# RWKV head pairs: scores and first masks inside the fifth level, products on four 64x64 tiles

### Which function is being tuned?

```python
def step(state, inp):
    r_t, w_t, k_t, v_t, a_t, b_t = inp
    sa = jnp.einsum('bhvk,bhk->bhv', state, a_t)
    state = (state * w_t[:, :, None, :] + sa[..., None] * b_t[:, :, None, :]
             + v_t[..., None] * k_t[:, :, None, :])
    return state, jnp.einsum('bhvk,bhk->bhv', state, r_t)
```

### Which lines change?

Scores of pair i + 1 are issued inside level 5 of pair i, between its two groups of products, and the first half of their masks, the seed and its transpose ahead of the additions of level 5. For this the scores get banks 0 to 3, and a level's products banks 4 to 7. `level` is split into `factors` and `blocks`. The first group now reads one half of the partitions and writes the other; the second group cycles over all four 64x64 tiles. So that operands lie where that needs them, ScalarE copies `x` in two halves that change places, and copies the seed across (`cross`); the seed is made in `m.acc`, and GpSimd fills only that. Several steps of all engines change places. The core of the diff:

```diff
+                def factors(i, l):
...
                             for j in range(2):
                                 r = halves(j)
-                                mm = nc.tensor.matmul(m.ps[r, 6 + e, t * RC:t * RC + RC], nt(r, e, t),
+                                mm = nc.tensor.matmul(m.ps[halves(1 - j), 5 + 2 * e, t * RC:t * RC + RC], nt(r, e, t),
                                                       inv[r, i % 2, 0, e, t], start=t == 0, stop=t == TT - 1,
...
+                def blocks(i, l):
...
+                                    r, s = halves(j), halves(1 - j)
+                                    b, back = a1[s, e, t], inv[s, i % 2, 1, e, t]
+                                    if k == 0:
+                                        mm = nc.tensor.matmul(m.ps[s, 5 + 2 * e, at:at + RC], b, back, start=False,
+                                                              stop=t == TT - 1, skip_group_check=True)
+                                    else:
+                                        mm = nc.tensor.matmul(m.ps[r, 4 + 2 * e, at:at + RC], back, b, start=t == 0,
+                                                              stop=t == TT - 1, skip_group_check=True)
...
                 def reads(i):
                     pe.wait_ge(wun, 2 * i + 2)
+                    pe.wait_ge(natural, 4 * min(i + 1, PAIRS - 1) + 4)
+                    pe.wait_ge(akvx, min(i + 2, PAIRS))
...
+                scores(0)
                 for i in range(PAIRS):
+                    if i >= 1:
+                        solve(i - 1)
                     turn(i)
+                    keyed_values(i)
...
-                    scores(i)
-                    if i >= 1:
-                        solve(i - 1)
+                    factors(i, 1)
                     if following(i):
-                        pe.wait_ge(natural, 3 * i + 2)
+                        pe.wait_ge(natural, 4 * i + 3)
                         dc.lows(pe, *following(i), low_banks)
-                    keyed_values(i)
-                    level(i, 1)
+                    blocks(i, 1)
...
                     for l in range(3, LEVELS):
-                        level(i, l)
+                        factors(i, l)
+                        if l == LEVELS - 1 and i < PAIRS - 1:
+                            scores(i + 1)
+                        blocks(i, l)
...
+                    for j in range(2):
+                        nc.scalar.activation(x[halves(1 - j), i % 2, :, :, 0:DH].rearrange("p e t n -> p t e n"),
+                                             m.ps[halves(j), 0].rearrange("p (t e n) -> p t e n", t=TT, e=2), ACT.Copy)\
+                            .then_inc(natural, 1)
...
+                def cross(i):
+                    act.wait_ge(seed, i + 1)
...
+                    for j in range(2):
+                        nc.scalar.activation(inv[halves(1 - j), i % 2, 1], seeds(i)[halves(j)], ACT.Copy)\
+                            .then_inc(crossed, 1)
...
-                    naturals(i)
                     if i >= 1:
                         results(i - 1)
-                    if following(i):
-                        dc.tanhs(act, i + first, *following(i), low_banks)
+                    naturals(i)
+                    cross(i)
...
                     taking(i, 1)
                     if following(i):
+                        dc.tanhs(act, i + first, *following(i), low_banks)
                         dc.powers(act, i + first, 0)
                     taking(i, 2)
...
                     n, then = i + first, following(i)
-                    masks(i)
+                    masks(i, 1)
+                    adding(i, 1)
+                    if i >= 1:
+                        reading(i - 1)
                     if then:
                         dc.sums(dve, n, then[0])
-                    adding(i, 1)
+                    adding(i, 2)
...
-                    if i >= 1:
-                        reading(i - 1)
-                    adding(i, 2)
+                    adding(i, 3)
                     if then:
                         dc.operands(dve, n, then[1], (i + 1) % 2)
-                    adding(i, 3)
                     if i >= 1:
                         stepping(i - 1)
...
+                        if l == LEVELS - 1 and i < PAIRS - 1:
+                            masks(i + 1, 0)
                         adding(i, l)
```

More of the change, by code:

```diff
@@ L2527, in turn @@
                         pe.wait_ge(dc.pooled, 5 * (i + first))
[L2528 to L2531, removed]
                     for j, v in enumerate((dc.ar[:, 0], dc.b, dc.kd[:])):
+                        if j != 1:
+                            pe.wait_ge(masked, 4 * i + 2 + j)
                         for t in range(TT):
@@ L2537, in scores @@
                 def scores(i):
-                    if i >= 1:
-                        pe.wait_ge(added, 2 * (LEVELS - 1) * i)
+                    if i + first:
+                        pe.wait_ge(dc.ready, 3 * (i + first))
+                    if i + first:
+                        pe.wait_ge(dc.pooled, 5 * (i + first - 1) + 2)
+                    if i == 0 and first:
+                        pe.wait_ge(dc.opened, 2)
+                    if i >= 1:
+                        pe.wait_ge(natural, 4 * i)
+                        pe.wait_ge(akvx, i)
+                        pe.wait_ge(dc.opened, 2 * (i + first))
+                    if i >= 2:
+                        pe.wait_ge(readx, 2 * (i - 1))
+                        pe.wait_ge(qsx, i - 1)
+                        pe.wait_ge(ptx, i - 1)
                     for k, l in enumerate((dc.bb, dc.kb)):
@@ L2569, in level @@
                     for e in range(2):
-                        if l > 1:
+                        if done:
                             pe.wait_ge(added, done - 1 + e)
@@ L2578, in level @@
                         mm.then_inc(product, 1)
+                def blocks(i, l):
+                    done = 2 * (LEVELS - 1) * i + 2 * (l - 1)
                     if l == 1:
-                        pe.wait_ge(akvx, i + 1)
+                        pe.wait_ge(crossed, 2 * i + 2)
                     for e in range(2):
+                        if l == 1 and i >= 1:
+                            pe.wait_ge(wun, 2 * (i - 1) + e + 1)
                         pe.wait_ge(taken, done + e + 1)
-                        for k in range(2 if l < LEVELS - 1 else 1):
-                            for t in range(TT):
+                        for t in range(TT):
+                            at = 2 * P + t * RC
+                            for k in range(2 if l < LEVELS - 1 else 1):
                                 for j in range(2):
[L2586 to L2592, removed]
+                                    r, s = halves(j), halves(1 - j)
[6 more added lines that the diff above has]
+                                                              stop=t == TT - 1, skip_group_check=True)
                         mm.then_inc(paired, 1)
```

81 lines of the change are left out of this document (39 added, 42 removed).

### What does the profiler show before the change?

How to read it: one execution, slowest core, us unless ns; L and a number is a source line. 1 busy time by engine, 2 the same in 40 slices (tenths; PEclk the granted TensorE clock), 3 DMA queues, 4 the chain that set the end, 5 groups by cost and what they waited for, 6 DMA issues and landing times. The chain is left out here.

```text
span 2650.0 us, 43597 instructions
## 1 busy us (share of the span) xinstructions
PE 2505.1 (95%) x18620; PEld 1986.1 (75%) x18620; DVE 1564.5 (59%) x2233; ACT 959.7 (36%) x1435; POOL 334.1 (13%) x258
## 2 busy tenths in 40 slices
PE   6999999999999999999889897999999998999998
PEld 5888766678887666788668786788878766788786
DVE  5375378753753787645456565855556696655532
ACT  5223224552232245533444243433322423433321
POOL 1000030030000300300442230300003101100011
PEclk9999999999999999999889998999999998999999
DMA  4333223133332222222100001423334212223231
GB/s 152 96 95 96 97 96 130 59 115 97 99 94 102 97 112 77 94 100 97 65 6 4 3 4 62 179 98 100 119 153 183 64 58 72 88 96 96 85 127 51
DMA packets 56992, 239.38 MB, mean 90 GB/s; under 512 B 6560, under 2 KB 7328, under 8 KB 48224
## 3 DMA queue, kind: packets, MB, share of 16 engines
q1 hardware_dynamic: 56800, 236.61, 25.7%
HBM read 232.39 MB, written 4.19 MB: 89 GB/s over the span
## 5 line engine op out<-in xcount | busy, mean ns | idle before, releaser
L471 PE MATMUL banks<-h,head 128*128 128x512 f32 x1776 | 415.5, 390 | 0.0
L471 PEld LDWEIGHTS banks<-h,head 128*128 128x128 f32 x1776 | 333.0, 188 | 68.9
L471 PE MATMUL banks<-h,pin_pair 128*128 128x512 f32 x1488 | 345.2, 390 | 0.0
L471 PEld LDWEIGHTS banks<-h,pin_pair 128*128 128x128 f32 x1488 | 278.4, 188 | 57.3
L471 PE MATMUL banks<-h,ff_pair 128*128 128x512 f32 x1296 | 298.3, 389 | 0.0
L471 PEld LDWEIGHTS banks<-h,ff_pair 128*128 128x128 f32 x1296 | 243.3, 188 | 50.4
L458 DVE TENSOR_TENSOR head<-first,head 128x1024 fp32r<-128x1024 f32 x74 | 90.4, 1221 | 106.7 <-ACT head L450 106.7
L3142 DVE TENSOR_TENSOR ff<-ff_c,ff 128x512 fp32r<-128x512 f32 x42 | 29.1, 692 | 203.4 <-ACT ff L3130 203.4
L471 PE MATMUL banks<-h,pab_pair 128*128 128x512 f32 x504 | 116.2, 389 | 0.0
L450 ACT ACTIVATE head<-first 128x1024 fp32r<-128x1024 f32 x74 | 78.3, 1058 | 91.9 <-PE banks L471 91.9
L471 PEld LDWEIGHTS banks<-h,pab_pair 128*128 128x128 f32 x504 | 94.6, 188 | 19.6
(11 more groups left out here) (589 smaller groups left out, 4917.1 us busy)
## 6 DMA issues: line engine op xcount, KB each, us to landing
first<-in_w_in SPq DMA_DIRECT2D x64, 512.0 KB, 3.6
first<-in_ffn_up SPq DMA_DIRECT2D x56, 512.0 KB, 3.7
dn_raw<-in_ffn_down SPq DMA_DIRECT2D x16, 1408.0 KB, 6.9
dil_ring<-in_ada_w SPq DMA_DIRECT2D x20, 1024.0 KB, 7.0
pin_raw<-in_w_in SPq DMA_DIRECT2D x32, 512.0 KB, 3.5
ff_raw<-in_ffn_up SPq DMA_DIRECT2D x28, 512.0 KB, 3.6
mla_ada_ring<-in_ada_w SPq DMA_DIRECT2D x12, 1024.0 KB, 9.6
first<-in_ab_in SPq DMA_DIRECT2D x22, 512.0 KB, 3.3
```

The lines of the kernel that those rows point to most:

```text
L471: mm = nc.tensor.matmul(bank, w(a, k), x(b, k), start=k == 0 and i == 0, stop=k == kt - 1 and i == 2)
```

### What were the times without the change?

| | us |
|---|---|
| median of 3 runs (2652.60 to 2654.12) | 2652.75 |
| the profiled execution | 2651.93 |
| its span in the profile | 2650.0 |
| TensorE busy in the span | 2505.1 (95%) |
| VectorE busy | 1564.5 (59%) |
| ScalarE busy | 959.7 (36%) |
| GpSimd busy | 334.1 (13%) |

### What was predicted before the run?

TensorE looked like the bound, but waits on VectorE's and ScalarE's ordered queues were taken to set each pair. Five pairs +16.4, openings -1 and last backward pair -2 gave +13.4 on 2651.93: 2665 us, range 2649 to 2679.

### What happened to the run time?

The kernel now needs 0.80% more time.

The changed kernel takes 2673.31 us (median of 4 runs, 2669.36 to 2679.95) against 2652.68 us for the kernel before (4 runs, 2649.90 to 2654.12). The ratio is 1.0080 with a 95% interval of 1.0065 to 1.0095: slower by some 21 us. The forecast was 2665 us in a range from 2649 to 2679. The four executions fall at 2669.4 us (two of them), 2677.3 and 2680.0, the two longer ones at the lower mean granted clocks (0.971 and 0.968 against 0.974 and 0.972). The profiled execution took 2677.25 us, 4 above the median; all that follows from its rows is read against the 2651.93 us of the profiled execution before, a difference of 25.3.

A forecast was written before the change was run, and what follows sets the result against it.

The forecast's parts named there:

- Four tiles: Second product group of levels 1 to 4: 32 products a half in 0.48 us, 15.1 ns each, 0.48 saved.
- rival 2: Products never start closer than 25 ns: +1.3 us a pair, +6.4, 2672 us; chance 0.03.
- The walk: One steady pair timed from level 5's first product group: 27.36 to 30.65 us, five times, +16.4.
- the closing term (4 x 0.48): Last backward pair keeps the shorter second product groups of four levels: -2 us, bounds -4 and 0.
- The boundary: From level 5's first product group to level 1's second: 13.05 us against 11.95 before, 1.1 more.
- The hold of level 2: ScalarE's copy of level 2 stands behind powers that wait for VectorE's sums: 2.95 us a pair.
- rival 3: Sums run before ScalarE's level 2 copy is due: 27.7 us a pair, 2651 us, no change; chance 0.13.
- Levels 3 and 4: Level 3's second group at 24.8; operands (2.5) and stepping (0.6) put level 4's additions at 29.85, pair end 30.65.
- The openings: Opening pairs have no reads and get the turn off the front: together -1 us, bounds -3 and +3.
- rival 1: TensorE's clock falls in the 3.1 us idle ahead of level 2's second group: +7, 2672 us; chance 0.20.
- The last backward pair: It has no next pair, hence no hold, and keeps the shorter second groups: -2 us, bounds -4 and 0.
- Rival 4: Engines work ahead, neither powers nor operands holding the level up: 26.0 us a pair, -10, 2642 us; chance 0.14.

The follow-up runs named there:

- both edits: Changed kernel with ScalarE's copy of level 2 ahead of the powers, and scores and first masks behind level 5 again: 2646.46 us, ratio 0.9982.
- the added products: Changed kernel with level 2's first product group issued four times over (three in an opening pair), same values: 2667.68 us, ratio 1.0060.

### Why was the prediction right, and where not?

The direction, the mechanism and the size of a pair were right; the two small terms of the sum had the wrong sign, one of them largely by the clock of the profiled execution.

- *Four tiles.* 64 products of a level run from 1412.01 to 1412.99, 15.3 ns each, as taken from the earlier trace rows. The floor of 25 ns, rival 2, is not there. What the runs add is that this price bought almost nothing: 0.26 us a pair, not 0.48 for each of four levels. The walk had this in it, as its level 2 waited for T and its level 4 for the operands; the closing term (4 x 0.48) had not.
- *The boundary.* The solve starts at 5.75 (5.9 in the walk) and B of level 1 at 13.03 (13.05). Putting scores and masks back behind level 5 gave 12.5 us in all, but 5.8 of the 13.7 us in the traces stand in the openings ahead of anything moved.
- *The hold of level 2.* TensorE idles 2.99 us (3.1 in the walk, of which 2.95 the hold), B starts at 19.52 (19.55). Taking the hold away gave back 19.4 us. Per pair it gave less than 2.95: first mask to first mask is 27.95 to 29.68 us, 1.9 less than 30.8 on the mean of the four pairs, since A of level 2 then stands behind the scan. The rest came from the two openings, 8.4 and 3.0 us by the first masks (22.79 and 24.60 us there), of which 4.3 stand ahead of F of level 2 and are not the hold's. So rival 3 fell by this row, and what it priced, 2.95 a pair, was too much.
- *Levels 3 and 4.* B of level 3 at 25.35 (24.8), a little later because B of level 2 ran at half clock. The operands took 1.8 us (1426.32 to 1428.12), not 2.5: GpSimd had finished. The two errors cancel, and the pair came out at 30.55 (30.65). Five pairs gave +16.9 where the sum has +16.4.
- *The openings: -1, with bounds of -3 and +3. They cost +5.4, and 1.3 more passed before the first scan of the stage.* I wrote "one turn, 1.46 each, at up to half clock twice that, less their own hold on sums", and gave the turn off the front and the hold about equal weight. The hold in the opening is 1.96 us, B of level 2 against F:

```profile
1384.78 1.98 PE L2586 MATMUL banks<-ru_inv,ru_sc 64*64 64x64 f32 x32
...
1388.71 0.37 PE L2606 MATMUL banks<-ru_inv,ru_a 64*64 64x64 f32 x2 [1.96 <-ACT ru_a L2720]
```

  but the products around it take twice their time: F lasts 1.98 us for 1.10, at the granted clock of 0.50. In the kernel before it stood at 0.98 there. I weighed rival 1, the clock, for the steady pairs alone, and not for the openings, where it fell furthest. Nor is the +5.4 the change's alone: up to F of level 2 the same instructions took 14.77 and 11.61 us in this execution, and 10.47 and 10.1 in others. With these shorter stretches the openings would have cost -0.4, near the forecast. Whether they cost anything on the mean of many executions is not shown.
- *The last backward pair: -2, with bounds of -4 and 0. It cost +1.8.* Two things were left out. The boundary ahead of that pair is the long one too, +1.1 by my own walk. And TensorE pauses in it without a wait that the profile shows; before, none of that kind stood in this pair:

```profile
1619.87 0.28 PE L2641 MATMUL banks<-ru_sc,ru_wu 64*64 64x64 f32 x4 [0.95 <-issue]
...
1623.34 0.28 PE L2659 MATMUL banks<-b_rp,ru_ken 64*64 64x64 f32 x4 [0.62 <-issue]
...
1627.36 0.27 PE L2606 MATMUL banks<-ru_inv,ru_a 64*64 64x64 f32 x2 [1.15 <-issue]
```

  -2 + 1.1 + 2.7 is 1.8, but that this sum comes out is luck in part, as its -2 for the four tiles is not borne out: with both edits the last pair, from its first mask to its last addition, takes 26.67 us on four tiles and 26.83 on two, with pauses of 2.8 and 1.8 us.
- *Rival 1* was half right: the clock falls, to 0.89 to 0.95 on the mean of most stretches of 30 us, where the forecast had 1.00 throughout; priced at +7. The Trainium skill, "TensorE: Matmul & The Clock Gate", section "HAM oscillation — how this bites in real kernels", describes bursts that start cold behind waits, and the 0.32 us products behind the hole agree. The price of the clock is not shown: with 1.00 in the steady pairs these became no shorter, and most of what the openings gained stood ahead of the added products.
- *Rival 4*, engines that work ahead, was the state that the edits reach: its condition was T of level 2 within 0.8 us of its F, and with that met (0.69 us) and the boundary undone a forward pair takes 26.5 to 26.9 us and a backward one 27.0 to 28.0 (26.0 in the rival). The total is 2646, not 2642.

### What carries over to other kernels?

Where each engine runs its instructions in one fixed order, ask of every copy that feeds the bound engine what stands ahead of it in its own queue and what that in turn waits for; here one line on ScalarE was worth most of the 21 us. Walk the steady loop instruction by instruction, but walk the first and the last round too: they hold other instructions and another clock, and their terms were the ones with the wrong sign. Before you put the difference between two traces down to an edit, compare the stretch ahead of the first instruction that it moves: here up to 5.8 us of the gain stood there. A faster group of products gains only what its consumer is free to take, which is read from the consumer's row, not from TensorE's.

### What was not expected of the hardware?

Pauses marked "issue", in which TensorE waits for nothing that the profile shows, take 7.0 us in the changed kernel and 14.3 in the kernel with both edits, which waits less for the other engines; on two tiles at a time it is 9.7. The largest line of the last two, four tiles first:

```profile
PE banks L2659 <- issue: 7.2, 7, 1.8
```

```profile
PE banks L2659 <- issue: 5.3, 7, 1.2
```

Four tiles may lose some of their gain in this way, up to the 4.6 us between the two; no run shows it by itself. The longest pause, 1.75 us, breaks into the middle of a run of `maps` products. What TensorE lacks in that time was not tried.

Copies of 64 partitions by ScalarE are as long as those of 128: two of 64x512 take 1.21 us, 0.60 each, next to one of 128x512 in 0.60. The prediction had only assumed it.

```profile
1407.37 1.21 ACT L2726 ACTIVATE ru_x<-banks 64x512 f32<-64x512 f32 x2
1408.60 0.60 ACT L2730 ACTIVATE ru_ben<-banks 128x512 f32<-128x512 f32 x1
```
